# The order of query tiles in a fused decoder block: rising and falling, or large and small by turns

### What does this kernel compute?

```python
def stick_breaking_block(q_blk, k_pre, v_pre, q_start):     # one tile of 128 queries
    z = einsum("bqhd,bkhd->bhqk", q_blk, k_pre) * scale
    mask = s[None, :] < t[:, None]
    sp = where(mask, softplus(z), 0.0)
    r = cumsum(sp, axis=3, reverse=True)
    a = exp(where(mask, z - r, -inf))
    return einsum("bhqk,bkhd->bqhd", a, v_pre)

# per layer
u = rms_norm(h, pre_mix_g);  p = u @ w_in                   # glu, q, k, v, gates
y_conv = silu(layer_norm(depthwise_conv31(a * sigmoid(gate)))) @ w_conv_out
y_attn = attention(q, k, v) @ w_attn_out
h = h + rms_norm((g_conv * y_conv + g_attn * y_attn) @ w_o, post_mix_g)
u = rms_norm(h, pre_ffn_g)
a, b = split(u @ w_ffn_in);  h = h + rms_norm((silu(a) * b) @ w_ffn_out, post_ffn_g)
```

### What does the change do?

Head pairs 0 and 7 keep their order (rising and falling). In pairs 1 to 6 the units are taken as tiles 15, 14, 1, 0, 13, 12, 3, 2, 11, 10, 5, 4, 9, 8, 7, 6. The tiles 2m and 2m + 1 stay together. Everything that is worked out from the list of units (dealing of the filler, waits, loads) follows the new list; no other line is changed.

```diff
     units = []
     for p in range(NP):
-        units += [(p, i) for i in (range(16) if p % 2 == 0 else range(15, -1, -1))]
+        if p == 0:
+            tiles = list(range(16))
+        elif p == NP - 1:
+            tiles = list(range(15, -1, -1))
+        else:
+            tiles = [i for m in (7, 0, 6, 1, 5, 2, 4, 3) for i in (2 * m + 1, 2 * m)]
+        units += [(p, i) for i in tiles]
     return units
```

### Where does the old version spend its time?

The page is one execution under the profiler, slowest core; times in us unless marked ns, Lnnn a source line. Parts: engine busy times, 40 slices in busy tenths (PEclk is TensorE's granted clock), DMA queues, the critical chain, the costliest instruction groups (busy, mean ns, idle before and its releaser), DMA issues.

```text
span 1874.3 us, 29235 instructions; the slowest of 8 cores (1848.1 to 1874.3 us)
## 1 busy us (share of the span) xinstructions
PE 1495.1 (80%) x10472; PEld 701.4 (37%) x10472; DVE 1247.3 (67%) x913; ACT 739.9 (39%) x1189; POOL 255.3 (14%) x355
## 2 busy tenths in 40 slices
PE   3678886988898875547569888357889999999998
PEld 2334453344453432213324433123334444444443
DVE  2799997899998867777869979974423232242222
ACT  5544443454444447785755534311122122121110
POOL 3211000011000024434300100001111010010000
PEclk9779998999998986678779988688989999999999
DMA  7497999789977799886998969797698353452231
GB/s 168 97 121 101 140 149 131 93 135 134 163 112 122 152 143 142 154 147 128 149 146 180 160 153 202 186 257 199 199 261 215 122 184 122 157 180 101 104 110 45
DMA packets 480189, 279.50 MB, mean 149 GB/s; under 512 B 408736, under 2 KB 441632, under 8 KB 471600
## 3 DMA queue, kind: packets, MB, share of 16 engines
q1 hardware_dynamic: 343712, 187.96, 45.6%
q0 software_dynamic: 100112, 59.25, 24.0%
q10 hardware_dynamic: 36224, 30.42, 6.4%
HBM read 194.20 MB, written 55.57 MB: 133 GB/s over the span
## 4 chain that ended last, share of the span: by engine, by line
PE 50%; DMA 13%; DVE 11%; issue 10%; ACT 7%; SPq 6%; POOL 2%; ACTq 1%; DVEq 0%; POOLq 0%
PE pp L1570 11%; PE pp L1635 8%; PE pp L1618 8%; PE pp L1622 7%; SPq L873 6%; DVE om L1285 5%; PE pp L1509 5%; DMA aT<-aw 3%; DVE aw L1294 3%; PE pp L1445 2%; PE pp L1594 2%; ACT yst L1199 2%; DMA ycs<-ycs_d 2%; DMA ycs_d<-yst 2%; PE pp L1465 2%
## 5 line engine op out<-in xcount | busy, mean ns | idle before, releaser
L1285 DVE TENSOR_TENSOR_SCAN om<-om,ones 128x144 f32<-128x144 f32 (+15 forms) x256 | 619.0, 2449 | 83.5 <-ACT om L1080 83.3
L1080 ACT ACTIVATE om<-pp 128x832 f32<-128x832 f32 (+12 forms) x352 | 293.9, 840 | 437.2 <-PE pp L1445 248.3
L1294 DVE TENSOR_TENSOR aw<-om 128x144 bf16<-128x144 f32 (+15 forms) x256 | 321.7, 1300 | 8.6 <-DMA aT<-aw 8.6
L1396 DVE TENSOR_TENSOR hT<-pp,sl 128x512 bf16<-128x512 f32 x88 | 60.2, 690 | 229.1 <-PE pp L1622 202.0
L1618 PE MATMUL pp<-u2T,wsl 128*128 128x512 bf16 x704 | 169.4, 384 | 12.4 <-DMA wsl<-wffin_bf 7.4
L1622 PE MATMUL pp<-u2T,wsl 128*128 128x512 bf16 x704 | 167.4, 381 | 0.0
L1570 PE MATMUL pp<-uT,wq 128*128 128x512 bf16 (+1 forms) x576 | 138.5, 382 | 31.4 <-ACT uT L1089 14.8
L1635 PE MATMUL pp<-wfo,hT 128*128 128x512 bf16 x704 | 152.6, 379 | 4.2 <-DVE hT L1396 4.2
L1249 ACT ACTIVATE sl<-pp 128x512 f32<-128x512 f32 x88 | 52.4, 597 | 258.8 <-PE pp L1618 253.5
L1509 PE MATMUL pp<-ubf,Dg 64*64 64x512 bf16 x1984 | 124.6, 392 | 28.1 <-ACT al L1115 11.8
L1445 PE MATMUL pp<-kp,qp 64*128 64x416 bf16 (+12 forms) x704 | 127.3, 363 | 24.0 <-ACT om L1080 23.9
(11 more groups left out here) (110 smaller groups left out, 1658.9 us busy)
## 6 DMA issues: line engine op xcount, KB each, us to landing
wsl<-wffin_bf SPq DMA_DIRECT2D x44, 1024.0 KB, 5.2
gtL<-gt_d SPq DMA_DIRECT2D x32, 512.0 KB, 4.9
wsl<-wo_bf SPq DMA_DIRECT2D x12, 1024.0 KB, 5.7
wffin_bf<-w_ffn_in POOLq DMA_DIRECT2D x22, 512.0 KB, 16.7
xt<-x SPq DMA_DIRECT2D x16, 512.0 KB, 7.0
y_d<-ys ACTq DMA_DIRECT2D x32, 256.0 KB, 5.4
yg<-y_d POOLq DMA_DIRECT2D x16, 512.0 KB, 6.9
gt_d<-sgt ACTq DMA_DIRECT2D x32, 256.0 KB, 4.8
```

What stands on the lines that cost most here:

```text
L1080: e.activation(out=om[s][:, :, b + off:b + off + w], in_=ppv(n % 2)[:, :, 0:w], func=AF.Sigmoid, scale=-0.125).then_inc(om_done, 1)
L1285: e.tensor_tensor_scan(out=keys, data0=keys, data1=ones1[:, 0:1].to_broadcast([128, n]), initial=1.0, op0=ALU.mult, op1=ALU.mult).then_inc ...
L1294: e.tensor_tensor(out=aw[u % 3][:, h, b:E], in0=om[u % 3][:, h, b + 1:E + 1], in1=om[u % 3][:, h, b:E], op=ALU.subtract).then_inc(mu_done, 1)
L1396: e.tensor_tensor(out=hT[:, hc, :], in0=bank(2 * fi + 1)[:, :], in1=sl[fi][:], op=ALU.mult).then_inc(f_dve, 1)
```

### How fast was the old version?

| | |
|---|---|
| time, median of 3 | 1871.95 us (1867.17 to 1888.26) |
| profiled execution: its time, its span | 1875.86 us, 1874.3 us |
| spans of the 8 cores | 1848.1 to 1874.3 us |
| busy: TensorE, VectorE, ScalarE, GpSimd | 80%, 67%, 39%, 14% of the span |
| mean granted TensorE clock, this core | 0.906 |
| scans (L1285) | 619.0 us in 256 |
| differences (L1294) | 321.7 us in 256 |
| sigmoids of the scores (L1080) | 293.9 us in 352 |

### What happened to the run time?

Change in run time: +4.7%.

The changed kernel takes 1963.99 us (median; 1951.35 to 1981.53) against 1872.03 us: ratio 1.0471, 95% interval 1.0425 to 1.0517. It is slower by 92 us; forecast were 1890 us and a range up to 1928 us. The ratios leave out executions in which one die runs slower than the other at a lower clock, or that stand over 1.5% above the fastest of their kernel; of these four that is the longest, and without it the difference is 89 us.

The account below looks back on a forecast made before the run. VectorE was taken to set the pace in head pairs 1 to 6, so its waits count: 1872 - 28 (saved turns) + 42 (holes after small pairs) + 5 (layer norm) = 1891 us; predicted 1890 us, range 1856 to 1928.

Parts of the forecast that it names:

- new holes after small pairs: Head pairs 1 to 6: VectorE waits for the next large tile's sigmoids, 7 us in each pair, 42 us lost.
- 5 us in the layer norm: Layer-norm stage: long scans beside short filler, and the reverse, lengthen waits such as VectorE's for the broadcast product, 5 us.
- saved turns: Turns through small tiles, too short to hide product and sigmoid, go away: 25 to 30 us of scans' sigmoid waits back.
- The hole after the smallest pair: After tiles 1 and 0, the next large tile's sigmoids wait on three score buffers: 5 to 6 us lost.
- The holes after the later small pairs: Same wait for sigmoids: 1 to 2 us lost after tiles 3 and 2, nothing after the longer pairs.
- 21 us of holes: Head pairs 4 to 6: their part of the waits after small pairs, put at 7 us in each head pair.
- The forecast's other side: TensorE and ScalarE work half the next large tile ahead, small pairs cover the rest, only turns are saved: 1850 us.

### Why the forecast had the direction and missed the size

The forecast was slower by 19 us: 42 us of new holes after small pairs and 5 us in the layer norm, less 28 us of saved turns. Measured were 92 us. The loss has two parts of about equal size, and the forecast missed both. In head pairs 1 to 3 late transposes beside batches of casts made most of it, which runs show. In head pairs 4 to 6 the order made chains of waits longer that the forecast put at 5 us; which chain is open.

- **What the forecast left out, the main cause in head pairs 1 to 3: late transposes beside batches of casts.** Casts are copies of weights from DRAM to DRAM, as bf16, on GpSimd's queue. The forecast has no term for TensorE's waits for transposed attention weights. The product of two tiles is issued four units after its first one. In the new order two of those four units are small behind each of the larger pairs, so that the product comes due sooner after its tiles were subtracted. The product of tiles 14 and 15 of head pair 0 stands at the end of tile 1's short part of the plan now, where it stood at the end of tile 13's long one: TensorE reached it 16 us after the subtraction (195.1 us) where it had been 26 us (207.9 us). GpSimd's batches of three or four casts made the slowest transposes land after 29.4, 19.5 and 20.5 us, where the median is 4.6 us, and TensorE waited 18.9, 10.8 and 11.6 us, one wait in each of head pairs 1 to 3, with all later scores of its program behind it. Before the change transposes of up to 25.3 us stood beside batches too, but the products were not yet due then, and TensorE's longest wait for one was 10.1 us. With all casts issued early, in head pair 0, in both orders, the three waits were gone, the gap between the orders fell from 92 to 53 us, and in pairs 1 to 3 from 49 to 11 us (43 to 14 us by the medians of the eight cores). With the casts set at later units of the new order the kernel took 1980.8 us and a wait of 24.2 us stood behind a batch beside another pair of tiles: both places that were tried cost. The Trainium skill (DMA: Bandwidth & Descriptors, section "Queues, rings and completion order") says that each DMA engine goes round the queues that have work, packet by packet; the late landings beside GpSimd's batches agree with that.
- **The hole after the smallest pair: right in mechanism and about right in size in pairs 1 to 3.** ScalarE has three score buffers, so the first large tile behind tiles 1 and 0 gets its sigmoids only when the large tile three before it has been subtracted. Estimated were 9 us until the next large tile has its sigmoids, 3.4 us covered, 5 to 6 us lost. With the casts early 11 us pass, 3.1 are covered, and 8.0, 6.6, 3.5, 8.4 and 10.0 us are lost in head pairs 1 to 5. Moving tiles 1 and 0 alone between the large ones cost 7 us of the kernel's time, and 15 us by the medians of the cores. In pairs 1 to 3 the whole alternation costs 11 to 14 us once no casts are there.
- **The holes after the later small pairs: 1 to 2 us, then nothing, was too little in pairs 4 to 6.** There the scans of tile 11, behind the small pair of tiles 3 and 2, waited 10.0 and 7.5 us in head pairs 4 and 5.
- **The saved turns: 25 to 30 us of the scans' waits for sigmoids was too much.** In pairs 1 to 3 those waits came to 15.5 us in all before. Half of the other 65.3 us stood in pairs 4 to 6 before large tiles (13.0, 3.8, 6.5 and 9.4 us before tiles 12, 13, 15 and 13), where the tile's size can't be the reason; that the layer norm made them is likely and not shown. A window that lost 13 us was read as one cause, and it has a wait of 3.0 us for transposes in it. What the turns gave back was not measured by itself.
- **Head pairs 4 to 6, with the layer norm and the output products: the most mis-sized part.** The forecast has 21 us of holes and 5 us of longer waits there, less a share of the saved turns. They lost 39 us (36 us by the medians of the cores). With only pairs 1 to 3 by turns the kernel took 1925.5 us, and pairs 4 to 6 were back (537.0 us, 529.6 us before; 517.4 and 519.7 us by the medians), so the loss comes from their own order. Scans there wait 88.3 us for sigmoids (65.3 before), and VectorE 44.4 us for the output products in PSUM that ScalarE has to bring out (15.0 before). Which link makes it stays open. The best hint is a run that dealt the filler by the tile that VectorE scans: the gap of these pairs fell to 15 us, but others grew and the whole gap stayed at 57 us. Making the layer norm's diagonal equally late in both orders left the gap of these pairs at 31 us.
- **The forecast's other side**, TensorE and ScalarE half a tile ahead, did occur and didn't save it. With the casts early TensorE had the first two chunks of tile 13 and part of its filler done by 269 us, and then stood 5.6 us until ScalarE, which walks one plan in order, could empty a bank behind the blocked sigmoid.

In sum, of 92 us: 38 from casts and transposes in pairs 1 to 3 (49 less 11; by the medians of the cores 28), 11 to 14 from the alternation itself there, 36 to 39 from pairs 4 to 6, of which no share of the casts is shown, and the few us that are left outside these pairs. The first is shown by runs, the place of the last too, its mechanism not. That the forecast had the direction rests on the holes, which are there; its size was short by two terms.

### What carries over to other kernels?

When an order of work units of different size is changed, turn every distance that the plan counts in units (a product four units later, a buffer three units back) into microseconds, and ask which transfer lived on the long ones. Bulk transfers that were harmless beside such slack become the limit without having changed; look for their late landings in the old trace, where no wait shows them yet. And price the stages apart: where no engine was full here, the reordering cost 36 to 39 us with the engines' busy times there unchanged, and an estimate from engine loads was too small. When a gap of a few microseconds decides, read all eight cores: the slowest ones alone had shown a change as free that cost 15 us on the median core.

### What was not expected of the hardware?

A wait of TensorE costs more than its length. The same product of 34 matmuls took 3.73 us after the wait of 18.88 us and 1.99 us before the change, when it followed other work:

```profile
207.93 1.99 PE L1465 MATMUL pp<-aT,vp 128*64 128x256 bf16 x34
```

The granted clock was 0.50 (1.2 GHz) from 214.0 to 217.6 us, during the slow product, and 1.00 (2.4 GHz) during the quick one; the windows with the holes show a mean of 0.80 to 0.83. Over pairs 1 to 3 the mean fell from 0.96 to 0.92 and TensorE's busy time rose from 344.0 to 359.2 us for nearly the same matmuls (3595 and 3621). The three waits don't account for all of that rise: with the casts early and the waits gone it was 360.5 us in the changed order and 350.2 us in the old one. Also, 24 casts in head pair 0 put off the start of head pair 1 by 63 us, while taking them out of pairs 1 to 6 gave the old order back only 7 us there (928.8 to 921.8 us; 10 us by the medians of the cores): spread over these pairs they had been nearly free.
